# Expert weights of two more loop groups in 2 MB transfers, expert 31's in smaller pieces, and three early steps reordered

## The chip, the core and the metric

The kernel runs on one core of one Trainium2 chip. The metric is device time in microseconds of one execution; the median of three runs of the kernel before is 1063.31 us (1062.19 to 1063.43). All weights are float32 and are read once from the chip's memory.

## The reference

One layer of a hybrid encoder for 256 frames and 16 meta tokens, width 1024: windowed attention and retention side by side, an output projection, and a mixture of experts. In short:

```python
h = concatenate([pad, meta, x])
proj = rms_norm(h, norm_mix_g) @ w_in
attn = rms_norm(swa_sink_attention(...)); ret = group_norm(retention(...)) * silu(g_r)
h = h + concatenate([attn, ret]) @ w_out
xf = rms_norm(h, norm_ffn_g)
top_vals, top_idx = top_k(xf @ router_w + router_b, 4)
combine = softmax weights of the 4 chosen experts, 0 elsewhere
for e in range(32):
    gu = xf @ w_gate_up[e] + b_gate_up[e]            # 1024 x 2048
    gate, up = minimum(gu[:, :1024], 7), clip(gu[:, 1024:], -7, 7)
    y = ((up + 1) * gate * sigmoid(1.702 * gate)) @ w_down[e] + b_down[e]   # 1024 x 1024
    h += combine[:, e] * y
```

## The kernel before

The kernel has two parts. The mixer (attention, retention, output projection, router) takes the first 150 us or so. Then follow 32 experts, one after another, each on up to 64 gathered tokens (a `round`; more rounds run only if an expert has more tokens than that).

An expert's weights are 12 MB: gate/up 8 MB, down 4 MB. In the code a chunk (`EC` = 6 per expert: `GU` = 4 of gate/up, `DOWN` = 2 of down) is 2 MB and fills one of `NSLOT` = 10 buffers of the SBUF tensor `ring`, `big(d)`. Experts are worked in `GROUPS` = 8 groups of `UNROLL` = 4, so a group has `BODY` = 24 chunks; a step works on the down weights of expert n and the gate/up weights of expert n + 1, and the first expert's gate/up (`HEAD`) comes ahead of group 0. `body_slot(j)` gives chunk j's buffer, and `body_before(j)` the chunk that had that buffer before.

SyncE issues all expert weights in one stream (`load_head`, `load_body`, L507 to L551). Ahead of each transfer it waits on the semaphore `chunk_used`, which TensorE raises when it is done with a chunk, until the chunk that held the buffer has been read. Where `whole(j, halves)` holds, two chunks go in one transfer of 4 MB (`load_gate_up` L475, `load_down` L490), and SyncE waits for the later of the two buffers. Otherwise each chunk goes by itself in 2 MB (`load_half` L480, `load_down_half` L495), or, for some down weights of the last experts listed in `row_part`, in four pieces of 0.5 MB (`load_rows` L486). Group 0 (`head=True`, experts 0 to 3) and group 7 (`end=True`) go in 2 MB pieces, groups 1 to 6 in 4 MB. TensorE waits for the landing of each chunk or pair (`wait_chunk`, `big_full`); the counts for it come from `early_full` and `body_full`.

TensorE's order in an `expert_step` (L1611) is: `gather` (L1544, the tokens of a later expert, 16 products), `spread(0)` (L1557, the last expert's result back to its tokens), `add_bias` (L1511), gate/up k = 0 to 7 (L1577) with `transpose_act` (L1589), `spread(1)` and `transpose_gsel` (L1562) ahead of k = 4, then `down` for both chunks (L1596). `add_bias(n)` needs two things of VectorE: `pick_ready` (`make_pick`, L993) and `gu_read`, raised by the second operation of `activate` (L1083 and L1084), which reads the gate/up banks of the expert before. `last_step` handles expert 31, and four output stores end the kernel (L565).

At the start SyncE loads xT, the transposed input, in four pieces with the gains of the first norm (`gain`) behind the first piece, while ScalarE's queue loads eight blocks of key, value and query weights (L624). VectorE multiplies xT by `gain` (L803), and the projections (L1319, L1324) begin on that. Until then TensorE multiplies ones by ones six times (L1312). Each float32 product shows as two records in the trace.

## Time and profile before

| | |
|---|---|
| median of 3 runs | 1063.31 us (1062.19 to 1063.43) |
| profiled execution | 1065.67 us, its span 1063.8 us |
| TensorE products busy | 1017.5 us (96%) |
| VectorE, ScalarE busy | 281.7 us (26%), 111.3 us (10%) |
| bytes moved | 425.46 MB, mean 400 GB/s over the span |
| SyncE's queue | 94.1% of 16 engines' time |
| 4 MB transfers | 50 of gate/up, 24 of down |
| 2 MB transfers | 28 of gate/up, 12 of down |
| 0.5 MB transfers | 16 of down |
| mean granted clock of TensorE | 0.986 |

Two resources are nearly full, TensorE and the queue of transfers. The shares are averages over the span, so they don't say which of the two is waited for at a given time; for that the chain of waits and the tables by stretches are read. The time of a profiled execution and its span differ by 1.9 us, which lies around the program's own instructions.

### The profile page before, as it was taken

What the parts mean: (1) busy time and instruction counts of PE and PEld (TensorE: products, weight loads), DVE (VectorE), ACT (ScalarE), POOL (GpSimd) and SP (SyncE); (2) the same over time, 40 slices, a digit from 0 to 9 for tenths busy, and PEclk for the clock granted to TensorE, in tenths of its full rate; (3) what the DMA queues carried; (4) which work ended last, traced back from release to release, by engine and by line L of the source; (5) the groups of instructions that cost most, each with busy time, mean ns of one, the idle gap of its engine ahead of it and who ended that gap; (6) DMA issues with size and microseconds to landing.
All of it is one profiled execution on the core that took longest, in us unless ns stands there. A gap on an engine that the chain in (4) does not pass through costs nothing.

```text
span 1063.8 us, 12086 instructions
## 1 busy us (share of the span) xinstructions
PE 1017.5 (96%) x4865; PEld 421.5 (40%) x4865; DVE 281.7 (26%) x631; ACT 111.3 (10%) x224; POOL 31.8 (3%) x31
## 2 busy tenths in 40 slices
PE   8999999999999999999999999999999999999987
PEld 5765454333333333333333333333333333333322
DVE  2442543222222222222222222122222212222212
ACT  2132131000000000000000000000000000000001
POOL 0710000000000000000000000000000000000000
PEclk9999999999999999999999999999999999999999
DMA  9923799998999999999999999999999999999996
GB/s 329 381 97 158 319 362 393 429 426 358 431 433 431 431 432 431 432 431 430 432 431 434 431 432 432 430 432 431 432 430 432 432 431 434 431 425 429 422 425 250
DMA packets 27640, 425.46 MB, mean 400 GB/s; under 512 B 2880, under 2 KB 2880, under 8 KB 12800
## 3 DMA queue, kind: packets, MB, share of 16 engines
q1 hardware_dynamic: 26464, 421.97, 94.1%
q10 hardware_dynamic: 1152, 3.15, 0.8%
q8 instruction: 18, 0.29, 0.1%
q14 instruction: 6, 0.05, 0.0%
HBM read 424.06 MB, written 1.05 MB: 400 GB/s over the span
## 4 chain that ended last, share of the span: by engine, by line
PE 62%; DMA 36%; DVE 1%; issue 0%; SPq 0%; ACT 0%; DVEq 0%
DMA ring<-in_w_down 36%; PE bank L1577 24%; PE bank L1596 14%; PE bank L1544 4%; PE bank L1557 4%; PE bank L1217 3%; PE bank L1182 3%; PE bank L1428 3%; PE bank L1324 1%; PE bank L1511 1%; PE bank L1589 1%; PE bank L1319 1%; PE bank L1562 1%; PE bank L1235 1%; PE bank L1225 0%; PE bank L1551 0%
## 5 line engine op out<-in xcount | busy, mean ns | idle before, releaser
L1577 PE MATMUL bank<-ring,xT 128*64 128x512 f32 x2048 | 453.1, 594 | 2.6 <-DMA ring<-in_w_gate_up 2.5
L1596 PE MATMUL bank<-ring,xT 128*64 128x512 f32 x992 | 232.9, 624 | 34.5 <-DMA ring<-in_w_down 34.5
L1577 PEld LDWEIGHTS bank<-ring,xT 128*64 128x64 f32 x2048 | 142.2, 137 | 270.5 <-issue 261.0
L1596 PEld LDWEIGHTS bank<-ring,xT 128*64 128x64 f32 x992 | 77.0, 143 | 188.0 <-issue 162.3
L1097 DVE TENSOR_TENSOR h<-h,bank 128x512 f32<-128x512 f32 x128 | 82.0, 682 | 261.4 <-PE bank L1557 261.4
L1050 DVE TENSOR_TENSOR xT<-bank,table 128x512 f32<-128x512 f32 x30 | 20.7, 691 | 215.0 <-PE bank L1544 215.0
L1557 PE MATMUL bank<-area 64*128 64x512 f32 x256 | 72.0, 640 | 0.9 <-ACT area L745 0.9
L1083 DVE TENSOR_SCALAR area<-bank 128x512 f32<-128x512 f32 x32 | 22.1, 692 | 189.4 <-PE bank L1577 189.4
L1544 PEld LDWEIGHTS bank<-area,xr 128*128 128x128 f32 x480 | 55.8, 191 | 24.3 <-issue 24.3
L1544 PE MATMUL bank<-area,xr 128*128 128x128 f32 x480 | 61.5, 281 | 0.0
L741 ACT COPY xT<-bank 128x512 f32<-128x512 f32 x31 | 18.1, 585 | 328.8 <-PE bank L1589 328.8
L737 ACT ACTIVATE area<-area 128x512 f32<-128x512 f32 x32 | 20.1, 630 | 231.0 <-DVE area L1083 231.0
L745 ACT COPY area<-bank 128x512 f32<-128x512 f32 x32 | 18.7, 586 | 224.8 <-PE bank L1596 224.8
L1217 PE MATMUL bank<-xT,ring 128*128 128x272 f32 x128 | 31.1, 393 | 0.0
L1182 PE MATMUL bank<-ring,xT 128*128 128x512 f32 x64 | 30.0, 596 | 0.0
L1428 PE MATMUL bank<-ring,xT 128*128 128x512 f32 x64 | 28.9, 594 | 0.0
L1589 PEld LDWEIGHTS bank<-table,area 128*128 128x128 f32 x128 | 17.9, 209 | 26.0 <-issue 26.0
L1217 PEld LDWEIGHTS bank<-xT,ring 128*128 128x128 f32 x128 | 24.2, 190 | 6.6 <-issue 1.9
L1589 PE MATMUL bank<-table,area 128*128 128x128 f32 x128 | 23.9, 310 | 0.0
L1557 PEld LDWEIGHTS bank<-area 64*128 64x128 f32 x256 | 19.4, 184 | 10.4 <-issue 3.0
L1087 DVE SCALAR_TENSOR_TENSOR area<-area 128x512 f32<-128x512 f32 x32 | 22.1, 692 | 1.1
L1090 DVE TENSOR_TENSOR area<-area 128x512 f32<-128x512 f32 x32 | 22.1, 692 | 1.1
(197 smaller groups left out, 431.4 us busy)
## 6 DMA issues: line engine op xcount, KB each, us to landing
ring<-in_w_gate_up SPq DMA_DIRECT2D x50, 4096.0 KB, 31.4
ring<-in_w_down SPq DMA_DIRECT2D x24, 4096.0 KB, 31.4
ring<-in_w_gate_up SPq DMA_DIRECT2D x28, 2048.0 KB, 17.2
ring<-in_w_down SPq DMA_DIRECT2D x12, 2048.0 KB, 14.2
ring<-in_w_in SPq DMA_DIRECT2D x8, 1024.0 KB, 15.0
ring<-in_w_down SPq DMA_DIRECT2D x16, 512.0 KB, 26.0
ring<-in_w_out SPq DMA_DIRECT2D x4, 1024.0 KB, 15.6
ring<-in_w_in ACTq DMA_DIRECT2D x8, 384.0 KB, 7.8
```

The source lines that it names most:

```text
L1083: V.tensor_scalar(gate, bank[0][:], LIMIT, None, ALU.min).then_inc(gate_sb, 1)
L1087: V.scalar_tensor_tensor(up, up, 1.0, gate, ALU.add, ALU.mult).then_inc(dv, 1)
L1090: V.tensor_tensor(up, up, sig, ALU.mult).then_inc(act_sb, 1)
L1097: V.tensor_tensor(o, o, bank[b[j]][:], ALU.add).then_inc(add_sb, 1)
L1182: ins = T.matmul(bank[(1, 7)[t] if g == VR else 2 * (g % 2) + t][:, 0:w], lhs, rhs, start=(k == 0), stop=(k == KT - 1))
L1217: ins = T.matmul(bank[banks[j]][:, 0:KEYS], src[:, kk * 512 + j * P:kk * 512 + (j + 1) * P], xT[:, k, :], start=(k == 0), stop=(k == KT - 1))
L1428: return T.matmul(bank[OUT_BANKS[2 * t + j]][:], xT[:, k, t * P:(t + 1) * P], out_chunk(k)[:, (k % 2) * D + j * 512:(k % 2) * D + (j + 1) ...
L1544: ins = T.matmul(bank[4][:, k * P:(k + 1) * P], xr[:, t, js[h0 + k]], sel[:, t, :], start=(t == 0), stop=(t == NT - 1))
L1557: ins = T.matmul(bank[b[j]][:], selT[r0:r0 + CAP, t, :], y[r0:r0 + CAP, :], start=True, stop=True)
L1577: ins = T.matmul(bank[f][CAP * j:CAP * (j + 1), :], lhs, half_cols(src[:, c0:c0 + FF], j), start=False, stop=(k == KT - 1))
L1589: ins = T.transpose(bank[3][:, i * P:(i + 1) * P], up[:, i:512:4], ident)
L1596: ins = T.matmul(o[CAP * j:CAP * (j + 1), :], left[:, i, CAP * c:CAP * (c + 1)], src[:, i * D + j * 512:i * D + (j + 1) * 512], start=(c = ...
```

## The change

- A constant `FINE` = 3. Groups 1 and 2 (experts 4 to 11 by their down weights) get a loop of their own on SyncE and on TensorE, in which every transfer is 2 MB; groups 3 to 6 keep 4 MB. The counts in `body_full` and `ROUND_FILLS` follow.
- Expert 31's gate/up weights: each 2 MB chunk comes in two transfers of 1 MB (`load_quarters`), with a semaphore of its own for the first (`gu_part`), and TensorE waits for each k = 0 to 7 by itself.
- Expert 30's first down chunk comes in four pieces of 0.5 MB (its key joins `row_part`), and TensorE takes it row by row.
- At the start `gain` is SyncE's first transfer; the first piece of xT goes to the head of ScalarE's queue. TensorE's products of ones are seven, not six.
- In the first step of group 0 `gather` moves from the head of the step to k = 2 of the gate/up loop; `spread` and its waits become local functions. VectorE does `make_pick(1)` ahead of the first `activate`.

The loop for further rounds on SyncE changes like the first one and is left out here.

```diff
--- before.py
+++ after.py
@@ -54,6 +54,7 @@
 EC = GU + DOWN
 UNROLL = 4
 GROUPS = E // UNROLL
+FINE = 3
 BIAS_PARTS = 12
 POWERS = 10
 
@@ -150,9 +151,10 @@
 
 HEAD_FILLS = fills(ring_slot, HEAD)
 EARLY_FILLS = fills(early_slot, BODY, EARLY_HALVES)
+FINE_FILLS = fills(body_slot, BODY, END_HALVES)
 BODY_FILLS = fills(body_slot, BODY)
 END_FILLS = fills(body_slot, BODY, END_HALVES, HOLE)
-ROUND_FILLS = [HEAD_FILLS[s] + EARLY_FILLS[s] + (GROUPS - 2) * BODY_FILLS[s] + END_FILLS[s] for s in range(NSLOT)]
+ROUND_FILLS = [HEAD_FILLS[s] + EARLY_FILLS[s] + (FINE - 1) * FINE_FILLS[s] + (GROUPS - 1 - FINE) * BODY_FILLS[s] + END_FILLS[s] for s in range(NSLOT)]
 
 
 def head_full(i, r):
@@ -167,11 +169,14 @@
     return s, 16 * (HEAD_FILLS[s] + n) + r * (16 * ROUND_FILLS[s])
 
 
-def body_full(j, g, r, end=False):
-
-    s, n = place(body_slot, j, END_HALVES if end else ())
-    before = HEAD_FILLS[s] + EARLY_FILLS[s] - BODY_FILLS[s] + n
-    return s, g * (16 * BODY_FILLS[s]) + r * (16 * ROUND_FILLS[s]) + 16 * before
+def body_full(j, g, r, end=False, fine=False):
+
+    s, n = place(body_slot, j, END_HALVES if end or fine else ())
+    each = FINE_FILLS[s] if fine else BODY_FILLS[s]
+    before = HEAD_FILLS[s] + EARLY_FILLS[s] + (FINE - 1) * FINE_FILLS[s] - FINE * BODY_FILLS[s]
+    if fine:
+        before = HEAD_FILLS[s] + EARLY_FILLS[s] - FINE_FILLS[s]
+    return s, g * (16 * each) + r * (16 * ROUND_FILLS[s]) + 16 * (before + n)
 
 
 def mixer_table():
@@ -383,7 +388,8 @@
         actT_ps, actT_sb = sem("actT_ps"), sem("actT_sb")
         y_sb = sem("y_sb")
         add_ps, add_sb = sem("add_ps"), sem("add_sb")
-        row_part = {k: [sem(f"row_part_{k[0]}_{k[1]}_{i}") for i in range(3)] for k in ((E - 3, 1), (E - 2, 1), (E - 1, 0), (E - 1, 1))}
+        gu_part = [sem(f"gate_up_part{c}") for c in range(GU)]
+        row_part = {k: [sem(f"row_part_{k[0]}_{k[1]}_{i}") for i in range(3)] for k in ((E - 3, 1), (E - 2, 0), (E - 2, 1), (E - 1, 0), (E - 1, 1))}
 
         def ret_bank(t, hd):
 
@@ -441,10 +447,9 @@
                 sp.dma_start(slot(pre_slot(c)).rearrange("p (k n) -> p k n", n=w),
                              w_in[:, k:k + n, c0:c0 + w]).then_inc(slot_full[pre_slot(c)], 16)
 
-            for j in range(4):
+            sp.dma_start(gain[:], a["g_mix"]).then_inc(ld_gain, 16)
+            for j in range(1, 4):
                 sp.dma_start(xT[:, 2 * j:2 * j + 2, :], a["xT"][:, 2 * j:2 * j + 2, :]).then_inc(ld_xT[j], 16)
-                if j == 0:
-                    sp.dma_start(gain[:], a["g_mix"]).then_inc(ld_gain, 16)
             sp.wait_ge(kv_part[3], 16)
             sp.dma_start(h[:], a["x"].rearrange("(t p) d -> p t d", p=P)).then_inc(ld_x, 16)
             for j in range(4):
@@ -479,6 +484,13 @@
                 rows = gu[bass.ds(e, 1), c // 2].rearrange("e p n -> (e p) n")
                 sp.dma_start(big(d), rows[:, (c % 2) * BIG:(c % 2 + 1) * BIG]).then_inc(big_full[d], 16)
 
+            def load_quarters(e, c, d):
+
+                rows = gu[bass.ds(e, 1), c // 2].rearrange("e p n -> (e p) n")[:, (c % 2) * BIG:(c % 2 + 1) * BIG]
+                for i in range(2):
+                    sp.dma_start(big(d)[:, i * SLOT:(i + 1) * SLOT], rows[:, i * SLOT:(i + 1) * SLOT]).then_inc(
+                        big_full[d] if i else gu_part[c], 16)
+
             def load_rows(e, c, d, parts):
 
                 rows = dn[bass.ds(e, 1)].rearrange("e p n -> (e p) n")[:, c * BIG:(c + 1) * BIG]
@@ -515,9 +527,9 @@
                         wait_mixer(ring_slot(i + 1))
                     load_gate_up(0, i // 2, ring_slot(i))
 
-            def load_body(g, r, head=False, end=False):
-
-                halves = EARLY_HALVES if head else END_HALVES if end else ()
+            def load_body(g, r, head=False, end=False, fine=False):
+
+                halves = EARLY_HALVES if head else END_HALVES if end or fine else ()
                 for j in EARLY_ORDER if head else range(BODY):
                     if end and j in HOLE:
                         continue
@@ -538,6 +550,8 @@
                         load_gate_up(g * UNROLL + (u + 1), c // 2, s)
                     elif whole(j, halves):
                         load_down(g * UNROLL + u, s)
+                    elif c < GU and end and u == UNROLL - 2:
+                        load_quarters(g * UNROLL + (u + 1), c, s)
                     elif c < GU:
                         load_half(g * UNROLL + (u + 1), c, s)
                     elif end and (g * UNROLL + u, c - GU) in row_part:
@@ -547,7 +561,9 @@
 
             load_head(0)
             load_body(0, 0, head=True)
-            with sp.Fori(1, GROUPS - 1) as g:
+            with sp.Fori(1, FINE) as g:
+                load_body(g, 0, fine=True)
+            with sp.Fori(FINE, GROUPS - 1) as g:
                 load_body(g, 0)
             load_body(GROUPS - 1, 0, end=True)
             sp.wait_ge(rounds_ready, 1)
@@ -620,6 +638,7 @@
         def _(act):
             S = nc.scalar
             w_kv = a["w_in"][0].rearrange("(k p) n -> p k n", p=P)
+            act.dma_start(xT[:, 0:2, :], a["xT"][:, 0:2, :]).then_inc(ld_xT[0], 16)
             for k in range(KT):
                 act.dma_start(start_weights(k), w_kv[:, k, 0:768]).then_inc(kv_part[k], 16)
             act.wait_ge(ld_x, 16 * 6)
@@ -1129,8 +1148,8 @@
                 for k in range(2, KT):
                     take_one(k, (4, 7)[k % 2], r * KT + (k + 1))
                 make_sel(2)
+                make_pick(1)
                 activate(r * E, r * ROUND_CH + base, r * PER_ROUND + (PRE + HEAD))
-                make_pick(1)
                 with dve.Fori(0, GROUPS - 1) as g:
                     for u in range(UNROLL):
                         e = g * UNROLL + u
@@ -1308,7 +1327,7 @@
 
             js = [slice(j * P, (j + 1) * P) for j in range(8)]
             pe.wait_ge(ones_set, 1)
-            for i in range(6):
+            for i in range(7):
                 T.matmul(bank[6][:, 0:P], ones[:], ones[:], start=True, stop=True)
             def keys_values(k):
 
@@ -1599,35 +1618,47 @@
                 if i == 3:
                     ins.then_inc(chunk_used, 1)
 
-            def wait_chunk(q, g, r):
+            def wait_chunk(q, g, r, fine=False):
                 early = isinstance(g, int) and g == 0
-                s, n = early_full(q, r) if early else body_full(q, g, r, isinstance(g, int))
+                s, n = early_full(q, r) if early else body_full(q, g, r, isinstance(g, int), fine)
                 pe.wait_ge(big_full[s], n)
                 return big(early_slot(q) if early else body_slot(q))
 
-            def wait_down(c, g, r, u):
-                return wait_chunk(u * EC + GU + c, g, r)
-
-            def expert_step(n, g, r, u, end=0):
-
-                if end < 2:
+            def wait_down(c, g, r, u, fine=False):
+                return wait_chunk(u * EC + GU + c, g, r, fine)
+
+            def expert_step(n, g, r, u, end=0, fine=False):
+
+                def gather_part():
                     pe.wait_ge(xg_sb, r * (E - 2) + g * UNROLL + (u + 1))
                     if u % 2 == 0:
                         pe.wait_ge(sel_ready, r * (E // 2) + g * (UNROLL // 2) + (u // 2 + 2))
                     gather(4 * (u % 2))
-                pe.wait_ge(y_sb, n + 1)
-                pe.wait_ge(selT_sb, n + r + 1)
-                pe.wait_ge(add_sb, n * (2 * NT) + 1)
-                spread(0)
+
+                def spread_first():
+                    pe.wait_ge(y_sb, n + 1)
+                    pe.wait_ge(selT_sb, n + r + 1)
+                    pe.wait_ge(add_sb, n * (2 * NT) + 1)
+                    spread(0)
+
+                def spread_second():
+                    pe.wait_ge(add_sb, n * (2 * NT) + 3)
+                    spread(1)
+                    pe.wait_ge(gsel_ready, n + 1)
+                    transpose_gsel()
+
+                early = isinstance(g, int) and g == 0 and u == 0
+                if end < 2 and not early:
+                    gather_part()
+                spread_first()
                 add_bias(n + 1)
                 pe.wait_ge(xg_sb, r * (E - 2) + g * UNROLL + (u + 1))
                 for k in range(KT):
+                    if early and k == 2:
+                        gather_part()
                     if k == 4:
                         transpose_act(n)
-                        pe.wait_ge(add_sb, n * (2 * NT) + 3)
-                        spread(1)
-                        pe.wait_ge(gsel_ready, n + 1)
-                        transpose_gsel()
+                        spread_second()
                         if end < 2:
                             pe.wait_ge(xg_sb, r * (E - 2) + g * UNROLL + (u + 2))
                     c = u * EC + k // 2
@@ -1636,17 +1667,22 @@
                         pe.wait_ge(sel_ready, r * (E // 2) + (E // 2 + 1))
                         gather_one(0, 4)
                         gather_one(1, 7)
-                    if k % 2 == 0:
-                        src = wait_chunk(c, g, r)
+                    if end == 2 and k % 2 == 0:
+                        pe.wait_ge(gu_part[k // 2], 16 * (r + 1))
+                        src = big(body_slot(c))
+                    elif end == 2 or k % 2 == 0:
+                        src = wait_chunk(c, g, r, fine)
                     gate_up(k, src, xg_of((u + 1) // 2, (u + 1) % 2, k))
                 pe.wait_ge(actT_sb, n + 1)
-                down(0, wait_down(0, g, r, u), range(4))
                 if end == 2:
+                    down_rows(E - 2, 0, g, r, range(4), actT, bank[2])
                     transpose_act(n + 1)
+                else:
+                    down(0, wait_down(0, g, r, u, fine), range(4))
                 if end:
                     down_rows(E - 4 + end, 1, g, r, range(4), actT, bank[2])
                 else:
-                    down(1, wait_down(1, g, r, u), range(4))
+                    down(1, wait_down(1, g, r, u, fine), range(4))
 
             def down_rows(e, c, g, r, rows, left, o):
                 for i in rows:
@@ -1693,7 +1729,10 @@
                         pe.reg_mov(limit, rounds)
                 for u in range(UNROLL):
                     expert_step(r * E + u, 0, r, u)
-                with pe.Fori(1, GROUPS - 1) as g:
+                with pe.Fori(1, FINE) as g:
+                    for u in range(UNROLL):
+                        expert_step(r * E + g * UNROLL + u, g, r, u, fine=True)
+                with pe.Fori(FINE, GROUPS - 1) as g:
                     for u in range(UNROLL):
                         expert_step(r * E + g * UNROLL + u, g, r, u)
                 for u in range(UNROLL - 1):
```

## Rows read from the trace of the kernel before

**Rows 1.** Chain of waits, transfers in it (start us, us, what)

```profile
401.24 28.17 DMA ring<-in_w_down
...
447.21 40.50 DMA ring<-in_w_down
...
913.49 40.50 DMA ring<-in_w_down
...
1003.90 35.05 DMA ring<-in_w_down
```

**Rows 2.** Table by stretches (length, busy by engine, clock, DMA share, GB/s)

```profile
240.00:276.00 36.00, 36.00 (x178) 13.40 (x175) 9.88 (x21) 3.21 (x6) 0.00 (x0) 1.00 0.92 377
...
246.00:248.00 2.00, 2.00 (x12) 0.62 (x10) 0.00 (x0) 0.00 (x0) 0.00 (x0) 1.00 0.52 221
...
1036.00:1048.00 12.00, 11.22 (x54) 4.02 (x52) 2.67 (x4) 1.80 (x3) 0.00 (x0) 1.00 1.02 407
```

**Rows 3.** Timeline of SyncE's issues (start, length, line, transfer, count)

```profile
229.70 3.76 SPq L495 DMA_DIRECT2D ring<-in_w_down  x2
249.30 10.78 SPq L475 DMA_DIRECT2D ring<-in_w_gate_up  x2
```

**Rows 4.** Single issues: start, then issue to last landing, four looks

```profile
L495 SPq DMA_DIRECT2D ring<-in_w_down x1: 328/328/328, 233.1 to 233.1; - x1
...
DMA to landing us min/median/max: 16.9/16.9/16.9
...
L475 SPq DMA_DIRECT2D ring<-in_w_gate_up x1: 353/353/353, 249.3 to 249.3; - x1
...
DMA to landing us min/median/max: 13.7/13.7/13.7
...
L495 SPq DMA_DIRECT2D ring<-in_w_down x1: 327/327/327, 977.4 to 977.4; - x1
...
DMA to landing us min/median/max: 30.4/30.4/30.4
...
L486 SPq DMA_DIRECT2D ring<-in_w_down x3: 434/1041/2904, 1036.1 to 1037.6; - x3
...
DMA to landing us min/median/max: 15.5/15.7/16.5
```

**Rows 5.** Timeline of TensorE, 238 to 262 us

```profile
242.04 7.04 PE L1596 MATMUL bank<-ring,xT 128*64 128x512 f32 x32
...
252.52 7.04 PE L1577 MATMUL bank<-ring,xT 128*64 128x512 f32 x32
```

**Rows 6.** Chain of waits, last 60 us, TensorE's down products

```profile
1039.08 3.65 PE bank L1596 x16
...
1051.01 5.32 PE bank L1596 x24
```

**Rows 7.** Timeline of TensorE, expert 31's gate/up (in brackets idle before)

```profile
1019.49 3.65 PE L1577 MATMUL bank<-ring,xT 128*64 128x512 f32 x16 [1.34 <-DMA ring<-in_w_gate_up]
```

**Rows 8.** Timeline, the start, SyncE, VectorE and TensorE

```profile
1.19 0.41 SPq L447 DMA_DIRECT2D gain<-in_g_mix  x1
...
5.03 0.72 DVE L803 TENSOR_TENSOR xT<-xT,gain 128x544 f32<-128x544 f32 x1 [3.63 <-DMA gain<-in_g_mix]
...
5.81 3.78 PE L1319 MATMUL bank<-ring,xT 128*128 128x256 f32 x8 [1.71 <-DVE xT L803]
...
11.59 1.89 PE L1319 MATMUL bank<-ring,xT 128*128 128x256 f32 x8
```

**Rows 9.** Timeline, group 0's first step, TensorE and VectorE

```profile
169.58 2.05 PE L1544 MATMUL bank<-area,xr 128*128 128x128 f32 x16
...
170.31 0.68 DVE L1084 TENSOR_SCALAR area<-bank 128x512 f32<-128x512 f32 x1
```

**Rows 10.** DMA queues, 275 to 390 us, then 390 to 980 (packets, MB, share)

```profile
q8 instruction: 5, 0.08, 0.3%
...
q1 hardware_dynamic: 9147, 254.55, 100.3%
```

4 lines of the change are left out of this document (3 added, 1 removed).

## Prediction

> **What bounds the kernel now.** I read the chain of waits first. Up to about 400 us it is TensorE alone; from there to the end its long links are transfers of `w_down` [rows 1]. So the kernel has two regimes. First TensorE sets the pace, while the queue of weight transfers runs beside it with a lead that the ring gives it. The queue is the slower of the two over an expert, so the lead shrinks, and from 401 us on TensorE waits for it. The queue's own pace is in the chain too: a 4 MB transfer of group 1 to 6 is followed by the next 9.714 us later (worked out below), which is 4.194 MB / 9.714 us = 432 GB/s. From then on the time of the end is: the last moment at which the queue stood empty, plus all bytes after it at the queue's pace, plus what TensorE does behind the last pieces.
>
> That sends the reader to the table by stretches: where is the queue not full while it still has work? From 240 to 276 us it moves 377 GB/s [rows 2], not 432. The missing share is (432 - 377)/432 x 36 us = 4.6 us. Nothing later repays that; it is at the end of the kernel as it stands.
>
> Where it comes from is in SyncE's issues [rows 3]: the last 2 MB piece of group 0 is issued at 233.13 (second of the pair that begins at 229.70), and then nothing until 249.30. That issue is the first 4 MB transfer of group 1; it has to wait until both of its 2 MB halves have been read. The last piece of before lands at 233.1 + 16.9 = 250.0, the 4 MB one at 249.3 + 13.7 = 263.0 [rows 4]: 13.0 us for what takes 9.7 when the queue is full.
>
> **Part 1: experts 4 to 11 in 2 MB pieces.** FINE = 3 puts groups 1 and 2 (24 transfers of 4 MB) into 48 of 2 MB. Each first half waits for its own buffer only. The buffers of the first pair are read by the 32 records of `down` that start at 242.04; half of them are done 3.5 us earlier than the whole, at about 245.6. So the piece can be issued at 245.8, not 249.3, while 233.13's piece is still in flight. The next pair's buffers are read by the 32 records from 252.52 [rows 5]: first half free at 256.0, second at 259.5.
> What is left of the hole, counted two ways. By last landings: queue 250.0, first half 250.0 + 4.9 = 254.9 (by its issue, 245.8 + 4.0 + 4.9 = 254.7, where 4.0 = 13.7 - 9.7 is issue to data of [rows 4]); third piece by the queue 264.7, by its issue 256.3 + 4.0 + 4.9 = 265.2. So 0.5 us is left, 4.1 saved. But sixteen engines work at it and not all are as late as the last: from 246 to 248 us their share is already down to 0.52 [rows 2], though the last landing is at 250.0. Engines that run dry at 246.6 and get data at 247.7 (245.8 plus the 1.8 us that the earliest need after an issue, an estimate from the same two rows) stand empty 1.1 us, then 0.7 at the next pair: for them 1.8 is left and 2.8 of the 4.6 saved. I take 3.5 saved, between the two; bounds 2.8 and 4.1.
> What the pieces cost: on a full queue, 48 transfers of 4 MB lie between the chain's links that land at 447.21 + 40.50 = 487.71 and 913.49 + 40.50 = 953.99 [rows 1]: 9.714 us each. Behind the latter come 11 pieces of 2 MB up to 977.4 + 30.4 = 1007.8 [rows 4]: 4.895 us each, 9.790 a pair. So a split costs 0.076 us, and 24 of them 1.8 us. All of it lies on the path, since the queue has no gap behind it. Group 2's twelve splits (0.9 of the 1.8) buy nothing: by then issues run tens of us ahead.
> Part 1 in sum: -3.5 + 1.8 = -1.7 us.
>
> The rule that speaks against this: the Trainium skill, page "DMA: Bandwidth & Descriptors", section "Anatomy of one DMA — SWDGE (gpsimd) path", gives a DMA a fixed cost of about 2.0 us on top of its bytes. Paid in full by all transfers that are added, it would make the kernel some 60 us slower; the rows of full queues show 0.04 us per added transfer, so here that cost is overlapped. It stands as a rival below with its own row.
>
> **Part 2: the end.** `load_quarters` brings expert 31's gate/up in eight pieces of 1 MB, and expert 30's first `down` half comes in four of 0.5 MB. TensorE waits 1.34 us for the first of those gate/up pieces now [rows 7], and starts `down` of expert 30 at 1039.08 when 2 MB have landed at 1003.90 + 35.05 = 1038.95 [rows 1, 6]. From there it has no wait for a transfer until 1056.33, the end of the 24 records that start at 1051.01 [rows 6]. With finer pieces: 0.5 MB take 1.29 us at the 407 GB/s of [rows 2], so four of them are 0.2 us dearer than one 2 MB piece, and I put the eight of 1 MB, of which no row exists, between those two sizes at 0.3 in all (0 to 0.5). The last row then lands at 1039.45, and only one row of work (0.9 us, a quarter of 3.65) is left: 1040.4 against 1042.7. But the next pieces now bind: the second half's last lands 5.1 us later, so TensorE is done at 1045.5 (now 1046.9); expert 31's second row lands at 1047.1, done at 1048.0 (now 1048.7); then 2.3 us of spreads and transposes, and six rows of 0.89: 1055.7 against 1056.3. The floor is the last landing, 1037.6 + 16.5 + 0.5 = 1054.6 [rows 4], plus one row: 1055.5. Gain 0.5 us, bounds 0 and 0.8.
>
> **Part 3: the start.** `gain` is now SyncE's first issue, the first piece of xT ScalarE's first; ScalarE's eight weight loads move back by one issue, about 0.4 us, and SyncE's three other xT pieces move up by one. The first product of VectorE starts at 5.03, after a wait for gain, and TensorE at 5.81 [rows 8]. Gain was second in its queue, issued at 1.19; first is 0.74, so at most 0.45 us is gained. Against it the first key/value weights are now second in ScalarE's queue, and could be what is waited for next. I take -0.3 (bounds -0.45 and +0.3). All of it reaches the end, since TensorE has no cover until the hole at 247 us. The first eight projections take 3.78 us where the same eight later take 1.89 [rows 8]: TensorE starts at its half clock. The seventh pair of warm-up products shortens the idle stretch before 5.81, which may let the clock rise sooner; if half of the slow stretch went, that would be 1 to 2 us. What no row shows I price at nothing, and keep 0 to -2.0 as its bounds. An odd start could also fall the other way, +0.5.
>
> **Part 4: the gather of the leading step, and `make_pick`.** In group 0's first step, `gather` (16 products, 169.58 to 171.6 [rows 9]) goes from ahead of the first spread to behind two gate/up products, so that the first buffers come free 2 us sooner and a transfer may start sooner. That buys nothing at the end: between there and 247 us the queue again waits for TensorE. And it uncovers a wait: `add_bias` needs VectorE's second read of the gate/up banks, which starts at 170.31 and takes 0.68 [rows 9]. Before, TensorE was in the gather until 171.6. Now it has only the first spread, 1.06 us from 169.65, done at 170.7, and waits for 171.05: +0.35 us, with all gate/up of expert 1 behind it (bounds 0 and +0.7). `make_pick(1)` ahead of `activate` (0.18 us in VectorE's idle time) keeps it from being later; left where it was it would cost another 1.5. TensorE's order is otherwise the same work. The mixing of new semaphores costs nothing, as they replace others.
>
> **Sum:** -1.7 - 0.5 - 0.3 + 0.35 = -2.15, rounded to -2.0 us for the unlike quality of the terms. The profiled execution took 1065.67 us with a span of 1063.8; I subtract from it (1063.7) and, since it was 2.4 us above the median 1063.31, give the forecast against the median: 1061.3 us.
>
> **What the sum leaves out.** TensorE's program grows by one more unrolled loop of four steps. While it walks through new code the instruction queue is active: 5 fetches in 115 us for 0.3% of sixteen engines, so 0.003 x 16 x 115 / 5 = 1.1 us of one engine each, and none from 390 to 980 us, where the loop's later turns run and SyncE's queue q1 is all there is [rows 10]. The new loop brings some five more near 490 to 600 us. Each delays one engine of sixteen; a transfer is complete when the last engine is, so it costs nothing unless it hits the engine that is already last, and then about 1.1 to 1.5. The Trainium skill (page "Runtime: NRT & Kernel Launch", section "Instruction fetch mechanics") says that a taken branch to code outside the current window stalls the engine for the fetch; in a stretch that waits for transfers anyway that would cost nothing.
>
> **Rivals.**
> A, the forecast, 1061.3 (1060.4 to 1062.2): 0.50, half of it on either side of 0.2%.
> B, more: the clock rises sooner at the start, or nearly all of the hole closes: -2.0 - 1.7 = -3.7, 1059.6. For it: the idle gap is shorter; against it: no row shows a rise that moves. 0.19.
> C, little: two of the new fetches meet the last engine, and TensorE, whose wait for 2 MB was the last link, waits for that: -2.0 + 1.5 = -0.5, 1062.8. 0.17.
> D, the pieces do not do what they are for: the first half, though free, is issued behind something that still waits, so the hole stays and only the price is paid: -2.0 + 3.5 = +1.5, 1064.8. Against it: the wait of each half is on its own buffer. 0.05.
> E, slower: new instruction fetches pile up on the engine that is last. Price 1.5 each; slower by over 0.2% from three such hits on (-2.0 + 4.5 = +2.5, 1065.8). For it: they come from one sequencer's queue; against it: the 0.3% of five of them in 115 us. 0.08.
> F, the fixed cost: were each of the 31 transfers added to pay the 1.8 us or so between issue and first data of the drained queue at 249.30, +56 us. [rows 1, 4] speak against it. 0.01.
>
> **Numbers.** Two tenths of a per cent are 2.1 us, about what a measurement of this kernel can tell from no change. Faster: half of A plus B, 0.25 + 0.19 = 0.44. Slower: E and F, 0.09. Same: 0.47. Range: from B with 0.9 to spare, 1058.7, to between D and C, 1064.2; outside lie part of B's tail, E, F and half of D.
>
> **What would show it.** Right: 240 to 276 us at about 410 GB/s or more instead of 377, SyncE's first issue of group 1 near 245.8, the 2 MB stretch up to 480 us at 428; the first wait for a transfer near 400 us; TensorE idle some 0.35 us before the bias products at 170.7; its last product about 2 us sooner. Wrong: the hole's share comes back at another place before 400 us, or landings of the last engine drift behind the first after 490 us, or TensorE's start moves by more than 0.5 us.

## The result, and the profile after

| | before | changed |
|---|---|---|
| median, 13 runs each | 1063.98 us (1061.61 to 1065.01) | 1064.93 us (1064.12 to 1067.33) |
| profiled execution | 1065.67 us, span 1063.8 | 1064.7 us, span 1062.9 |

The ratio is 1.0015, with an interval from 1.0008 to 1.0022: the changed kernel is 1.6 us slower. That is also the distance of the means of the 13 runs (1063.7 and 1065.3 us); their medians lie 0.95 us apart. The forecast was 2.0 us faster. The two profiled executions say the opposite of the timed runs, which is the first thing to explain.

The page of the changed kernel:

```profile
span 1062.9 us, 12225 instructions
PE 1018.3 (96%) x4867; PEld 420.0 (40%) x4867; DVE 281.7 (27%) x631; ACT 111.3 (10%) x224; POOL 31.9 (3%) x31
...
q8 instruction: 22, 0.36, 0.1%
...
L1596 PE MATMUL bank<-ring,xT 128*64 128x512 f32 x2048 | 453.3, 594 | 3.3 <-DMA ring<-in_w_gate_up 3.2
L1615 PE MATMUL bank<-ring,xT 128*64 128x512 f32 x992 | 233.4, 623 | 30.8 <-DMA ring<-in_w_down 30.8
```

L1596 is gate/up (before: L1577) and L1615 is `down` (before: L1596). TensorE waits 30.8 us for down weights (before 34.5) and 3.3 for gate/up (2.6), so TensorE's waits over the whole are nearly as they were. Queue q8 fetches instructions: 22 blocks, four more than before (18 on its page).

**The hole.** The table by stretches (start and end, span, busy us of PE, PEld, DVE, ACT, POOL with counts, granted clock, DMA share, GB/s):

```profile
240.00:276.00 36.00, 36.00 (x178) 13.29 (x176) 9.87 (x21) 2.80 (x5) 0.00 (x0) 1.00 1.00 412
246.00:248.00 2.00, 2.00 (x12) 0.60 (x10) 0.36 (x2) 0.00 (x0) 0.00 (x0) 1.00 0.91 385
400.00:480.00 80.00, 80.00 (x396) 30.57 (x394) 20.01 (x40) 6.52 (x12) 0.00 (x0) 1.00 1.01 428
```

From 240 to 276 us the queue moves 412 GB/s where it moved 377 [rows 2], and the share from 246 to 248 us is 0.91, not 0.52. From 400 to 480 us the 2 MB pieces move 428 GB/s; the kernel before moved 432 there.

SyncE's issues (start, us that the group spans, queue, line), then two groups of single issues (times of issue; issue to landing) and TensorE's records:

```profile
230.96 3.76 SPq L507 DMA_DIRECT2D ring<-in_w_down  x2
247.13 14.24 SPq L485 DMA_DIRECT2D ring<-in_w_gate_up  x4
```

```profile
L485 SPq DMA_DIRECT2D ring<-in_w_gate_up x1: 353/353/353, 247.1 to 247.1; - x1
DMA to landing us min/median/max: 9.9/9.9/9.9
...
L485 SPq DMA_DIRECT2D ring<-in_w_gate_up x1: 343/343/343, 250.5 to 250.5; - x1
DMA to landing us min/median/max: 11.5/11.5/11.5
```

```profile
243.31 7.04 PE L1615 MATMUL bank<-ring,xT 128*64 128x512 f32 x32
253.79 7.03 PE L1596 MATMUL bank<-ring,xT 128*64 128x512 f32 x32
```

The first half goes out at 247.13, 3.8 us after the 32 records that free it begin (243.31), as the prediction had it; its second half at 250.5. But the records begin 1.27 us later than before [rows 5]: TensorE has lost that much on the way to 243 us. The lead that the closed hole gives shows later: behind the hole, TensorE's first wait for expert weights ends at 429.46 us (1.92 us long) in the kernel before and at 482.33 (0.57) here. The prediction expected it near 400 us, since it took the start of the transfer in [rows 1] (401.24) for the start of the wait, which comes when that transfer lands, at 429.41.

**The end.** TensorE's records at the end of the changed kernel:

```profile
1039.05 1.08 PE L1615 MATMUL bank<-ring,xT 128*64 128x512 f32 x4 [0.19 <-DMA ring<-in_w_down]
...
1045.54 2.26 PE L1615 MATMUL bank<-ring,area 128*64 128x512 f32 x8 [0.28 <-DMA ring<-in_w_down]
...
1050.01 5.37 PE L1615 MATMUL bank<-ring,area 128*64 128x512 f32 x24
```

The last down products end at 1050.01 + 5.37 = 1055.4; before, they ended at 1056.33 [rows 6].

### The profile page after: what moved, and what is told of

Same layout as the page of the kernel before. It is cut to its first block, busy times and chain, and to the rows that moved or that the text cites. A ratio compares the mean times of both kernels' runs of the same rounds, so it can differ in the third digit from the quotient of the medians.

```text
span 1062.9 us, 12225 instructions
## 1 busy us (share of the span) xinstructions
PE 1018.3 (96%) x4867; PEld 420.0 (40%) x4867; DVE 281.7 (27%) x631; ACT 111.3 (10%) x224; POOL 31.9 (3%) x31
## 4 chain that ended last, share of the span: by engine, by line
PE 65%; DMA 32%; SPq 2%; DVE 1%; issue 0%; ACTq 0%; ACT 0%; DVEq 0%
DMA ring<-in_w_down 28%; PE bank L1596 26%; PE bank L1615 14%; PE bank L1563 4%; PE bank L1576 4%; DMA ring<-in_w_gate_up 3%; PE bank L1236 3%; PE bank L1201 3%; PE bank L1447 3%; SPq L498 2%; PE bank L1343 1%; PE bank L1530 1%; PE bank L1608 1%; PE bank L1338 1%; PE bank L1581 1%; DMA ring<-in_w_in 1%
## 5 line engine op out<-in xcount | busy, mean ns | idle before, releaser
L1596 PE MATMUL bank<-ring,xT 128*64 128x512 f32 x2048 | 453.3, 594 | 3.3 <-DMA ring<-in_w_gate_up 3.2
L1615 PE MATMUL bank<-ring,xT 128*64 128x512 f32 x992 | 233.4, 623 | 30.8 <-DMA ring<-in_w_down 30.8
L1596 PEld LDWEIGHTS bank<-ring,xT 128*64 128x64 f32 x2048 | 142.2, 137 | 270.8 <-issue 258.0
L1615 PEld LDWEIGHTS bank<-ring,xT 128*64 128x64 f32 x992 | 75.8, 143 | 185.4 <-issue 155.0
```

The costliest lines, as they stand in the source:

```text
L1596: ins = T.matmul(bank[f][CAP * j:CAP * (j + 1), :], lhs, half_cols(src[:, c0:c0 + FF], j), start=False, stop=(k == KT - 1))
L1615: ins = T.matmul(o[CAP * j:CAP * (j + 1), :], left[:, i, CAP * c:CAP * (c + 1)], src[:, i * D + j * 512:i * D + (j + 1) * 512], start=(c = ...
```

## The experiments

The kernels ran on three chips, the first four together, the next four, and the last four; each ratio is against the kernel before on the same chip, with its 95% interval. Edits are against the kernel before, and `...` marks code left out. Functions of the changed kernel that one of these kernels does not use can still stand in its source; they are not called.

| kernel | median us (runs) | before beside it | ratio | span of its profile |
|---|---|---|---|---|
| start_only | 1064.78 (11) | 1063.81 | 1.0007 (0.9997 to 1.0017) | 1061.9 |
| gather_only | 1064.33 (11) | 1063.81 | 1.0012 (1.0003 to 1.0021) | 1062.2 |
| fine3_only | 1064.91 (11) | 1063.81 | 1.0014 (1.0003 to 1.0024) | 1061.1 |
| code_only | 1064.90 (11) | 1063.81 | 1.0015 (1.0005 to 1.0026) | 1063.4 |
| end_only | 1063.71 (12) | 1063.55 | 0.9993 (0.9983 to 1.0003) | 1059.8 |
| split2_only | 1062.77 (12) | 1063.55 | 0.9992 (0.9980 to 1.0004) | 1060.9 |
| split2_end | 1063.17 (12) | 1063.55 | 0.9992 (0.9981 to 1.0003) | 1061.4 |
| before_again | 1063.48 (1) | 1063.55 | none | 1061.6 |
| code_twice | 1065.59 (12) | 1064.08 | 1.0018 (1.0010 to 1.0027) | 1061.6 |
| no_start_gather | 1063.82 (11) | 1064.08 | 0.9996 (0.9987 to 1.0005) | 1061.0 |
| start_again | 1064.44 (11) | 1064.08 | 1.0005 (0.9996 to 1.0014) | 1062.4 |
| split2_end_again | 1062.58 (11) | 1064.08 | 0.9983 (0.9974 to 0.9991) | 1060.9 |

A tenth of a per cent is about what one of these intervals leaves open on either side, and the printed medians can lie half a microsecond nearer together than the ratio says (gather_only 0.5 us for 1.3, code_only 1.1 for 1.6). So the small ones are read together with their profiles.

**code_only.** The second loop on SyncE and TensorE, but every transfer in it is 4 MB as before. Only code is added.

```diff
+FINE = 3
+FINE_FILLS = fills(body_slot, BODY)
...
-            with sp.Fori(1, GROUPS - 1) as g:
+            with sp.Fori(1, FINE) as g:
+                load_body(g, 0, fine=True)
+            with sp.Fori(FINE, GROUPS - 1) as g:
                 load_body(g, 0)
...
-                with pe.Fori(1, GROUPS - 1) as g:
+                with pe.Fori(1, FINE) as g:
+                    for u in range(UNROLL):
+                        expert_step(r * E + g * UNROLL + u, g, r, u, fine=True)
+                with pe.Fori(FINE, GROUPS - 1) as g:
```

> Kernel before with the second loop, but both loops in 4 MB transfers: only code is added, no transfer is changed. Theory C: four more instruction fetches between 490 and 620 us, the gap between first and last landing of a transfer grows there from about 2.6 to 4.1 us, and the kernel is 0.5 to 1.6 us slower (1.6 if the kernel before usually ends with the last engine 2.6 us behind, less if it usually ends as in its profile, 4.1 behind). Theory P: no difference, within 0.3 us.

Measured: 0.15% slower (0.5 to 2.8 us), as much as the changed kernel, without one changed transfer. What is new shows in the queues from 480 to 620 us, first of before_again, then of code_only (packets, MB, share of 16 engines):

```profile
q1 hardware_dynamic: 2070, 60.49, 100.4%
```

```profile
q1 hardware_dynamic: 2065, 60.33, 100.2%
q8 instruction: 4, 0.07, 0.2%
```

Four fetches stand where there was none, 1.0 to 1.1 us each in the trace. A transfer is complete when the last of 16 engines has done its share. I took, for the last weight transfer of each kernel, the time of the first and of the last of its 16 landings (us):

```
without the second loop          first    last     between
before (its first profile)       1050.10  1054.12  4.0
before_again                     1050.07  1052.87  2.8
start_only                       1049.85  1052.64  2.8
gather_only                      1049.92  1052.67  2.8
start_again                      1050.42  1053.16  2.7
end_only                         1048.10  1051.12  3.0
split2_only, split2_end, _again                    3.2, 3.0, 3.0
with it
changed kernel                   1050.01  1054.18  4.2
fine3_only                       1047.16  1051.91  4.8
code_only                        1049.67  1053.70  4.0
no_start_gather                                    4.6
code_twice                                         3.6
```

Without the loop the last engine is 3.0 us behind the first on the mean of nine, with it 4.2 us. The time of the change says more than the end does: at 480 us the means are 2.4 us without the loop and 2.6 with it, at 700 us they are 2.4 and 3.8, and in each of the five the step up falls among the added fetches. It isn't one engine alone: at the last transfer four to seven of the 16 landings come more than 2.9 us behind the first where the loop was added, and none to three where it wasn't. In code_only the distance grows from 2.5 to 3.6 us between 543 and 640 us, in the stretch of the four fetches, and is not made good later; in the changed kernel it grows from 2.5 to 4.2 at the fetch of 544.9. TensorE waits for the last engine, so this reaches it. Its records at the end, of before_again and then of code_only:

```profile
1036.87 3.65 PE L1596 MATMUL bank<-ring,xT 128*64 128x512 f32 x16 [0.77 <-DMA ring<-in_w_down]
...
1048.72 5.37 PE L1596 MATMUL bank<-ring,area 128*64 128x512 f32 x24
```

```profile
1038.65 3.65 PE L1615 MATMUL bank<-ring,xT 128*64 128x512 f32 x16 [0.80 <-DMA ring<-in_w_down]
...
1050.50 5.37 PE L1615 MATMUL bank<-ring,area 128*64 128x512 f32 x24
```

Both wait for the same piece, and code_only is 1.8 us later at it and at all that follows; timed, it is 1.6 us. At this piece, the last one whose landing TensorE waits for, the lag is 2.0 us in before_again and 4.15 in code_only, with the first engine 0.4 us earlier there: that is the 1.8. (The 2.8 of before_again in the list holds a fetch at 1040.6, which came after that piece.)

**before_again.** The kernel before, unchanged, profiled a second time.

> The kernel before, looked at once more. Theory C: its first profile was one with an unusual late instruction fetch on the engine that is last (4.0 us between first and last landing at the end); the usual gap is 2.6 to 2.8 us, so here the last landing is 1.2 us earlier against the first. Rival: the gap is again 4 us, and then the added code can't be what costs.

Measured: a span of 1061.6 us, 2.2 less than its first profile. The first engine is done with the same 4 MB piece at 543.40 us in one and 543.36 in the other, so TensorE's work and the stream are alike up to the middle; the last engine stands 2.6 us behind it in the first profile and 2.0 in the second. In the first profile one fetch, at 1011.4, met the engine that was already last, and its distance went from 2.6 to 4.15 us. At the piece on which TensorE waits at the end (1038.95 and 1036.73) the first engine is again at the same time and the last one 4.2 and 2.0 us behind: the 2.2 us between the two spans are this lag. So the profile on which the prediction rests carried by chance what the new loop brought in all five profiles with it. The changed kernel's 4.4 us near that piece were compared with a 4.2 that none of the other eight profiles without the loop shows there (2.0 to 3.3), and that hid the loss.

**code_twice.** Like code_only, with TensorE's loop over groups 3 to 6 cut in two.

```diff
-                with pe.Fori(1, GROUPS - 1) as g:
+                with pe.Fori(1, FINE) as g:
...
+                with pe.Fori(FINE, 5) as g:
+                    for u in range(UNROLL):
+                        expert_step(r * E + g * UNROLL + u, g, r, u)
+                with pe.Fori(5, GROUPS - 1) as g:
```

> code_only with TensorE's loop over groups 3 to 6 cut into one over groups 3 and 4 and one over 5 and 6: the same work and the same transfers, a second further copy of the loop's code. Theory C: four more fetches near 720 to 830 us, the gap between first and last landing at the end 4.0 to 5.5 us against 4.0 in code_only and 2.8 in the kernel before, so 1.6 to 3.2 us slower than before and not faster than code_only. Rival (the cost of code_only lay elsewhere, as in one change of loops or in SyncE's code): same as code_only or as before.

Measured: 0.18% slower (1.1 to 2.9 us), with four more fetches between 700 and 850 us, where code_only has none:

```profile
q8 instruction: 4, 0.07, 0.2%
```

The distance goes from 2.2 to 3.2 us at the first added loop and to 3.7 at the second. At the end it is 3.6, below the 4.0 to 5.5 that was expected. That a kernel with an added loop is slower is confirmed a second time, on another chip; that each further one costs as much is not: 0.03% between the two kernels is less than the intervals can tell. So the times alone don't part TensorE's added code from SyncE's, which both kernels have; that it is TensorE's fetches is read from the traces, where the second added loop, on TensorE alone, brings four q8 fetches and raises the lag without any change on SyncE.

The profiles agree with the timing once the scatter of the start is taken out. From TensorE's release of the same buffer, at 152.9 to 155.1 us, to the end of the span lie 906.7 us in before_again, 907.1 and 907.3 in start_only and start_again, and 908.7 in both code_only and code_twice: 1.4 to 2.0 us more. The first profile of before, with its hit, has 909.0.

**fine3_only.** The whole of part 1: two loops, groups 1 and 2 in 2 MB.

```diff
+FINE_FILLS = fills(body_slot, BODY, END_HALVES)
...
-                halves = EARLY_HALVES if head else END_HALVES if end else ()
+                halves = EARLY_HALVES if head else END_HALVES if end or fine else ()
```

> Kernel before with groups 1 and 2 in 2 MB pieces by a loop of their own, nothing else. Theory P (the forecast's terms): 3.5 us of the hole closed, 1.8 us paid for 24 splits, so 1.7 us faster. Theory C (the new loop's code is fetched at 490 to 600 us and hits the engine that is last): closing and paying as said, but the last engine's landings fall 1.5 us further behind the first, so 0 to 0.3 us faster, and as slow as that only from 490 us on.

Measured: 0.14% slower, against a forecast of 1.7 us faster. Its stretches:

```profile
240.00:276.00 36.00, 36.00 (x184) 14.36 (x180) 10.40 (x22) 3.39 (x6) 0.00 (x0) 1.00 0.99 411
400.00:480.00 80.00, 78.63 (x386) 29.56 (x382) 20.24 (x41) 6.74 (x13) 0.00 (x0) 1.00 1.01 428
```

and the same of code_only:

```profile
240.00:276.00 36.00, 36.00 (x178) 13.49 (x175) 9.88 (x21) 3.36 (x6) 0.00 (x0) 1.00 0.93 384
```

The pieces do close the hole: 411 GB/s against 384 with the same code. The splits cost what was forecast. What takes the gain is the code, which code_only has too: 1.0014 and 1.0015 leave the pieces themselves worth nothing that can be measured, with about 0.15% either way open. Both expectations missed the time, that of theory C (0 to 0.3 us faster) too.

**split2_only.** One loop, as before, in which the first two pairs of each group go in 2 MB: 12 splits, no added code on TensorE.

```diff
+BODY_HALVES = (0, 2)
-BODY_FILLS = fills(body_slot, BODY)
+BODY_FILLS = fills(body_slot, BODY, BODY_HALVES)
...
-                halves = EARLY_HALVES if head else END_HALVES if end else ()
+                halves = EARLY_HALVES if head else END_HALVES if end else BODY_HALVES
```

> No new loop: in the loop of groups 1 to 6 the first two pairs of every group go in 2 MB pieces (12 splits, not 24), everything else as before. Theory C and the measured terms: 2.4 us of the hole closed, 0.9 paid, no code added, gap between first and last landing near 2.7 us at the end, so 1.5 us faster than before and 3 us faster than fine3_only. Rival (pieces as such cost what they bring): same time as fine3_only.

Measured: 0.9992, 0.8 us faster, not resolved from no change by itself; the expected 1.5 lies inside the interval. Its lag at the end is 3.2 us, where 2.7 was expected. It is the version to build on, since the hole's gain comes without the loop's price.

**end_only.** The 1 MB pieces of expert 31's gate/up and the 0.5 MB pieces of expert 30's first down half.

```diff
-        row_part = {k: ... for k in ((E - 3, 1), (E - 2, 1), (E - 1, 0), (E - 1, 1))}
+        row_part = {k: ... for k in ((E - 3, 1), (E - 2, 0), (E - 2, 1), (E - 1, 0), (E - 1, 1))}
...
+                    elif c < GU and end and u == UNROLL - 2:
+                        load_quarters(g * UNROLL + (u + 1), c, s)
...
+                    down_rows(E - 2, 0, g, r, range(4), actT, bank[2])
```

> Kernel before with the end of the change alone: expert 31's gate/up in 1 MB pieces, expert 30's first down half in 0.5 MB pieces. The forecast's term: last landing 0.5 us later, TensorE's last products 0.5 us sooner, so 0.5 us faster. Rival (smaller pieces delay the stream by as much as they bring TensorE forward): within 0.2 us of no change. In the profile of the changed kernel TensorE was done 0.9 us sooner behind a last landing at the same time.

Measured: 0.9993, 0.7 us, again inside its interval. Its profile shows the mechanism: TensorE is behind each piece as it lands, and the last 24 records begin at 1046.87, where before_again has 1048.72. Of that difference the greater part is not the pieces' doing (below).

```profile
1038.63 2.21 PE L1611 MATMUL bank<-ring,xT 128*64 128x512 f32 x8 [0.56 <-DMA ring<-in_w_down]
...
1046.87 5.38 PE L1611 MATMUL bank<-ring,area 128*64 128x512 f32 x24
```

**gather_only.** The moved gather, with `make_pick(1)` ahead of `activate`.

```diff
+                early = isinstance(g, int) and g == 0 and u == 0
+                if end < 2 and not early:
+                    gather_part()
+                spread_first()
...
+                    if early and k == 2:
+                        gather_part()
...
+                make_pick(1)
                 activate(r * E, r * ROUND_CH + base, r * PER_ROUND + (PRE + HEAD))
-                make_pick(1)
```

> Kernel before with the gather of the first step moved alone (and make_pick ahead of activate). Theory G: TensorE idles 0.4 us ahead of the bias products at about 171 us and is 0.6 us later at the first 4 MB issue of group 1 (249.9 instead of 249.3); 0.4 to 0.7 us slower, all of it kept to the end. Rival: the queue's earlier first piece gives it back, no difference.

Measured: 0.12% slower, the interval above 1. TensorE's bias products, of gather_only and of the changed kernel (the brackets hold the idle time before them and what ended it):

```profile
170.39 0.65 PE L1526 MATMUL bank<-bias,area 96*64 96x512 bf16 x4 [0.42 <-DVE area L1099]
```

```profile
171.75 0.64 PE L1530 MATMUL bank<-bias,area 96*64 96x512 bf16 x4 [0.42 <-DVE area L1103]
```

The wait that was forecast at 0.35 is 0.42 us in both. Between two of TensorE's releases of buffers on either side of it (154.85 and 249.10 us in before, 154.11 and 249.01 in gather_only) lie 94.90 us instead of 94.25, 0.65 more, so the wait is not the whole of it. Timed it is 1.3 us, give or take 1. The same stretch lasts 94.90 us in the changed kernel too, and 94.24 or 94.25 in the twelve that leave the gather where it was, so 0.65 is firm. Nothing pays it back, as the prediction said: from 240 to 276 us gather_only moves 383 GB/s, like a kernel with the hole open and shifted.

**start_only and start_again.** The start alone, twice, on two chips.

```diff
+            sp.dma_start(gain[:], a["g_mix"]).then_inc(ld_gain, 16)
-            for j in range(4):
+            for j in range(1, 4):
...
+            act.dma_start(xT[:, 0:2, :], a["xT"][:, 0:2, :]).then_inc(ld_xT[0], 16)
...
-            for i in range(6):
+            for i in range(7):
```

> Kernel before with the start of the change alone: gain first on SyncE, first piece of xT at the head of ScalarE's queue, seven products of ones. Theory S (the new start delays the key/value weights; in the changed kernel's profile TensorE waits 1.2 and 1.0 us for them and is 0.6 us late at 155 us): TensorE's first wait is for w_in, the whole is 0.3 to 1.0 us slower. Forecast's theory: 0.3 us faster. Rival (the clock): the first full-clock product moves by some us from run to run, and the time follows that and not the queue order, within 0.5 us of no change.

> start_only once more, to narrow its interval. Theory S: 0.3 to 1.0 us slower. Forecast's theory: 0.3 us faster. If the clock rises before 8 us in this profile, theory S expects it to fall back when TensorE waits for the key/value weights.

Measured: 1.0007 and 1.0005, each inside its interval and both on the slow side. TensorE's first projections, in before_again, start_only, start_again and the changed kernel:

```profile
5.67 3.78 PE L1319 MATMUL bank<-ring,xT 128*128 128x256 f32 x8 [1.57 <-DVE xT L803]
```

```profile
5.61 3.75 PE L1334 MATMUL bank<-ring,xT 128*128 128x256 f32 x8 [1.09 <-DMA ring<-in_w_in]
```

```profile
5.81 4.05 PE L1334 MATMUL bank<-ring,xT 128*128 128x256 f32 x8 [1.28 <-DMA ring<-in_w_in]
```

```profile
5.75 1.10 PE L1338 MATMUL bank<-ring,xT 128*128 128x256 f32 x4 [1.23 <-DMA ring<-in_w_in]
7.89 2.08 PE L1338 MATMUL bank<-ring,xT 128*128 128x256 f32 x4 [1.04 <-DMA ring<-in_w_in]
```

VectorE's product is no longer what TensorE waits for; the first key/value weights are, now second in ScalarE's queue. The wait has changed its name and not its end: 5.6 to 5.8 us in all four.

**no_start_gather.** The changed kernel with the start and the gather put back, so fine3_only and end_only together.

> The changed kernel without its start and without its moved gather: groups 1 and 2 in 2 MB pieces by their own loop, and the smaller pieces at the end. By the terms measured so far: hole -2.4, splits +1.6, code +1.6, end -0.5, so 0.3 us slower than before (-0.7 to 1.3) and 1 us faster than the changed kernel. Rival: start and gather cost nothing, and it is 1.5 us slower like the changed kernel.

Measured: 0.9996, 0.4 us faster and within what was expected, where the changed kernel has 1.0015. So the start and the gather together cost 0.19%, 2.0 us with about 1.2 either way open, as the two were timed on different chips; apart they cost 0.06% and 0.12%, which is the same sum.

**split2_end and split2_end_again.** split2_only and end_only together, on two chips.

> split2_only with the smaller pieces at the end as well. Theory C with the end's term: 2.0 us faster than before. Rival: not faster than split2_only, or same as before.

> split2_end once more, to narrow the interval of the version that is to beat both kernels. Theory C: 0.8 to 2.0 us faster than before, over 2 us faster than the changed kernel. Rival: no difference from before within 0.5 us.

Measured: 0.9992 and 0.9983, on the mean some 1.3 us faster than the kernel before; the second interval leaves no change out. The first is 0.9 us where 2.0 were expected, and no faster than split2_only on the same chip, so by it alone the end's pieces add nothing; the second lies in its range (0.8 to 2.0). Against the changed kernel's 1.0015 that is 0.27%, 2.9 us. Its stretches show the hole closed and the later pace kept:

```profile
240.00:276.00 36.00, 36.00 (x177) 13.43 (x174) 9.88 (x21) 3.28 (x6) 0.00 (x0) 1.00 1.00 415
400.00:480.00 80.00, 77.07 (x372) 29.48 (x370) 20.01 (x40) 6.52 (x12) 0.00 (x0) 0.98 1.00 432
```

## Why the prediction was wrong

**The step that failed** stands under "What the sum leaves out": the new loop's fetches were priced at nothing unless one met the last engine. Five kernels with the loop stand 1.2 us above nine without it in the last engine's lag, and the one that adds nothing but the loop is timed 1.6 us slower. The mechanism was written down, the odds were wrong: rival E, slower by fetches, had 0.08. Rival C, with one and a half for the fetches, had their size; the sum then lacked the gain to stay below zero. Rival D (1064.8 us, 0.05) comes nearest to the time, by luck: its hole stays, and here it closed. That a fetch delays the engine that has it is shown by the growth of the lag at the fetches, by 1.5 and 1.7 us at a single one (1011.4 in before, 544.9 in the changed kernel). With four to seven late engines and not one, a hit on the single last engine isn't needed; why the fetches fall so that 1.2 us are lost nearly every time, no run here settles.

Two of the prediction's own signs of being wrong came in: the last engine's landings drift behind the first after 490 us, and TensorE's start moved by more than 0.5 us (0.6).

The fetches alone don't make the sum. The start and the gather, forecast at +0.05 us together, are timed at 1.9 one by one and 2.0 together, of which the traces explain 0.65 (the gather) and, in one execution, 0.6 (the start). The hole and the end gave less than was taken. Each of these terms is gone through below.

The Trainium skill (page "Runtime: NRT & Kernel Launch", section "Instruction fetch mechanics") has the sequencer fetch blocks of 16 KiB through its own DMA queue, the crossing being mostly hidden. The block size agrees: 0.36 MB in 22 packets. Whether TensorE itself stalls at a fetch isn't read here; for the stream of weights, which had no room beside the fetches, the cost is not hidden, and there the runs decide: 1.6 us.

**The base.** The prediction read its terms from an execution 2.4 us above the median and set the forecast against that median, as if the excess lay outside the trace. Against before_again 2.2 us of it lie inside, in the lag at the piece TensorE waits for. The 16 landings of the last transfers would have shown 2.6 become 4.15 us at one fetch, so that a hit does happen, at a price of 1.5. The median of three runs, 1063.31, was besides 0.7 us below that of the 13 (1063.98): of the 3.6 us between forecast and measured median (1061.3 and 1064.93) that much is the base.

**The hole: mechanism right, size too large.** The forecast of 410 GB/s and of the issue 3.8 us into the records of the pair hold. What is left is (431 - 412)/431 x 36 = 1.6 us, so of 4.6 some 3.0 were saved by that view. But 377 GB/s was the lowest of its kind: before_again has 379 there and the other kernels without the pieces 383 to 386, against which 412 GB/s are 2.3 us. Counted from TensorE's second release of the pair, the first engine is done with the 8 MB behind the hole 18.9 to 19.9 us later in the six kernels with the pieces and 22.2 to 22.4 us later in the eight without. So 2.3 to 3.5, the middle 2.9, where I took 3.5 with 2.8 as the lower bound. The step that was mis-sized is the 4.6 us itself: the DMA share in the same row, 0.92 against 1.00 on a full queue [rows 2], says that the engines stood empty for some 0.08 x 36 = 2.9 us on the mean, so 4.6 was too much to start from.

**The price of the splits: right.** (0.076 us is the price of a split, and a split adds one transfer; the 0.04 us per added transfer in the prediction is half of it by a slip.) 428 GB/s was forecast and measured, and from behind the hole to the end of group 2 the stream lost 1.6 us (forecast 1.8). split2_only has half as many splits.

**The end: right in sign, a little short.** With the last landing in the same place (1054.18 and 1054.12) TensorE's last down products end 0.9 us sooner, and the stream ahead of it got 0.6 us longer (forecast 0.5). That leaves 0.3 us net, where 0.5 was forecast. Timed, it is 0.7 us, which its interval does not part from either.

**The gather: right in kind, short in size.** 0.42 us of wait for VectorE's read against 0.35, 0.65 in all, the upper bound being 0.7. The timed 1.3 us (0.3 to 2.2) leaves open whether there is more.

**The start: wrong sign.** -0.3 was taken; the two kernels with it alone are +0.06% on the mean, 0.6 us, which their intervals don't resolve. The step that failed is "at most 0.45 us is gained": the weights were next and were as late. That the change moves the clock isn't shown either way (four of eleven profiles with the old start have an early rise, one of three with the new start, which lost it again). The clock rises at different times from one execution to the next: in end_only, which has the old start, the same eight projections go at full clock,

```profile
5.66 1.99 PE L1334 MATMUL bank<-ring,xT 128*128 128x256 f32 x8 [1.56 <-DVE xT L818]
```

as they do in fine3_only, code_twice and no_start_gather, where TensorE is then some 2 us sooner at the start of the experts. The other seven with the old start, and start_only and start_again, take 3.4 to 4.1 us. That is where most of end_only's low span comes from. In the changed kernel's profile the clock was up from 4.4 us, and went back to half, 1.2 GHz, while TensorE stood in the second of its two waits for weights:

```profile
8.00:11.00 3.00, 3.00 (x6) 2.07 (x7) 0.91 (x2) 0.00 (x0) 0.00 (x0) 0.50 1.03 412
```

Its release of a buffer at 155.47 us comes 2.4 to 3.0 us behind the same one in the kernels that had kept an early rise (152.5 to 153.1), and 0.6 behind before (154.85). Whether that wait takes the early rise away as a rule stays open, since it was seen in one execution; neither start_only nor start_again had an early rise to lose.

**The sum again, with what was measured,** against before_again: start +0.1 to +0.6, gather +0.65, hole -2.3 to -3.5, splits +1.6, stream and tail at the end -0.3, code +1.2 to +1.8: from -0.3 to +2.1, the middle +0.9. The profiles differ by 1062.9 - 1061.6 = 1.3 us, the ratio says 1.6. The parts timed one by one (0.06 + 0.12 + 0.14 - 0.07 = 0.25%) come to more than the 0.15% of the whole, within their intervals.

## What to carry to other kernels

When a stream of transfers fills the DMA engines, a copy of a loop body isn't free even if the engine that runs it waits anyway: its instruction fetches go through the same engines, and the slowest of them sets every landing. Change the pattern inside the loop that is there (12 splits, two in each group, beat 24 splits in a loop of their own), and cost added code like a transfer. And before reading a term of 2 us out of one profile, look at a second one of the same kernel: here the scatter between two of them, 2.2 us, was as large as the effect.

## What the runs showed that was not expected

- A lag of one DMA engine was not made good on a full queue: in code_only it was 2.5 us at 543, 3.6 at 640 and 4.0 at the last transfer, issued near 1037.
- With nine to thirteen transfers issued and not yet landed, SyncE's issues can take 1 to 11 us each, where others take 0.3 to 0.4. In the chain of the changed kernel they appear as steps of their own, behind the small pieces of the end (start, us):

```profile
1010.04 5.18 SPq L498
1015.27 2.13 SPq L498
```

- The half clock at the start differs between executions and not between kernels, and is worth some 2 us: eight float32 products in 1.99 or in 3.78 us by kernels whose start is the same.
- After the first turns of a loop there are no more fetches: none from about 390 to 980 us in before [rows 10], over five turns of a loop of four unrolled steps.
